# Four edits to a one-core layer kernel: where the first projection starts, how per-head rows are spread, who forms the memory weights' low parts, and in which order parts are made

## The chip, the cores and the metric

The kernel runs on one NeuronCore of one Trainium2 chip. The metric is device time in microseconds (us), from the start to the end of one execution. The engines are TensorE (PE in the profile; PEld is its weight load), VectorE (DVE), ScalarE (ACT), GpSimd (POOL) and SyncE (SP, which here only issues transfers). Each runs its own instruction stream in order; semaphores join them.

## The reference

One layer is computed for 640 tokens: 512 of a prompt and 8 streams of 16. All data are fp32.

```python
n = rms(x, g_norm_mix)                   # n = x * rstd * g
proj = n @ w_in                          # 50 column tiles of 128: glu 8, r/k/v 24, low-rank 2, gates 16
u = proj[:512] * sigmoid(proj[512:1024]) # conv branch: causal depthwise conv of 31 taps, layernorm, silu
pm = pr + (pr_prev - pr) * mu_shift      # token shift, then the RWKV-7 recurrence over r, w, k, v, kk, a
y = (y - mean) * rsqrt(var + eps)        # per head of 64 channels, then * ln_x_g + ln_x_b
y = y + bonus * v;  rwkv_out = (y * g) @ w_o_rwkv     # bonus: one value per head and token
h = x + (gates * (conv_out, rwkv_out)) @ w_out
mk, mv = rms(mem, g_mem) @ w_k_mem, rms(mem, g_mem) @ w_v_mem      # 256 memory tokens
h = h + cross_attention(rms(h, g_norm_x) @ w_q_x, mk, mv) @ w_o_x
h = h + (silu(n3 @ w_gate) * (n3 @ w_up)) @ w_down;   y_out = rms(h, g_norm_final)
```

## The kernel before

**Tiles and slots.** Activations lie with channels on the 128 partitions and 640 tokens along the row (8 tiles of 128 channels). All weights come as 174 slots of 128x1024 (one tile of 128 output channels, 8 input tiles), in an order fixed in SLOTS: glu 8, rkv 24, lora 2, gate 16, conv 8, orwkv 8, out 8, mk 8, mv 8, q 8, ox 8, then three thirds of the feed-forward (f0 16, d0 8, f1 16, d1 8, f2 12, d2 8).

**Split products.** A dense product is made in fp32r, a form that TensorE takes in one pass, from high and low parts: `hi = fp32r(a)`, `lo = a - hi`, and hi*lo + hi*hi + lo*hi. For each slot SP loads `raw` (load_slots, line 297), ScalarE makes `whi` (hi_part, L306) and GpSimd makes `wlo` (lo_part, L317). Each is double buffered by the slot's parity. `dense` (L339) then issues 8 input tiles x 3 products x 2 halves of 320 tokens, 48 matmuls, into PSUM tile `ps[0]` or `ps[1]`. The high part of slot m waits until the products of slot m-2 are done (`mm_done`), since it overwrites their weights. Activations are split in the same way: VectorE writes a normalised tile (`normed_tile`, L398), ScalarE its high part (`high_tile`, L359) and GpSimd its low part (`low_tile`, L408). A plain fp32 matmul, also used in the kernel, takes four passes, and the trace records it as two entries.

**Start.** SP loads x, the constants, two slots and `wmask`. ScalarE squares the 8 tiles of x (L353), TensorE sums them with fp32 matmuls (L380), ScalarE takes the root (L355), VectorE the reciprocal (L388). Only then are the 8 tiles normalised, and the glu slots start tile by tile (`split=("xl_ready", 0)`). Glu slots come in pairs, value then gate. After a pair ScalarE makes tanh of the gate (L954) and VectorE multiplies it in (L1196 to L1200), and `ps[0]` is held until then. During rkv VectorE also carries the taps of the depthwise conv (L1226).

**Behind the recurrence.** The recurrence (L451 on TensorE) ends near 871 us. Then TensorE forms head means (L1679) and sums of squares (L1632), ScalarE a root and VectorE a reciprocal, `rstd16`, one row per head. For each of 8 tiles TensorE spreads `rstd16` and the bonus `bon` from 16 rows to 128 with `erow2`, and makes the output gate with `gup` (L1691: three fp32 products, 6 matmuls). VectorE does five operations on them (L1365 to L1376); ScalarE and GpSimd split the result for the orwkv slots (L1071, L1555).

**Memory slots.** mk and mv multiply by 256 memory tokens, so a slot is only 24 matmuls. ScalarE makes whi, evacuates PSUM (L1096) and, during mk, makes the high parts of the query's input; GpSimd makes wlo of the slots and the low parts of the query's input; `raw` has two buffers.

**ox and feed-forward.** In ox each iteration makes the weight's high part and then waits for the activation's tile, and so does GpSimd. In the f loops ScalarE makes whi of slot n0+1 at the top of an iteration, waits for VectorE, makes tanh (L1161), whi of n0+2, waits again, and copies the high part of the hidden tile (L1164); GpSimd mirrors this.

## Time and profile before

| | us |
|---|---|
| median of three runs | 1875.26 (1873.01 to 1877.08) |
| the profiled execution | 1871.7, its span 1870.0 |
| PE busy | 1676.8 |
| DVE, POOL, ACT busy | 835.1, 598.7, 457.6 |
| start to first rkv product | 117.9 |
| spread stage | 896.4 to 963.6 |
| memory slots | 1101.5 to 1172.1 |
| ox and f0 | 1310.9 to about 1492 |

The profile is read from what bounds a stage: where PE has no gap the number of matmuls and the granted clock set its length; where it has gaps, the row after a gap names what released it. A duration in a row is from an instruction's start to its end, and includes time in which it could not proceed. The granted clock of a window is 1.00 at 2.4 GHz and 0.50 at 1.2 GHz.

### The profile page before, as it was taken

Reading aid. Unit: us, or ns where it says so; the run is one execution under the profiler, and the core shown is the slowest. Engines: PE = TensorE matmul, PEld = TensorE weight load, DVE = VectorE, ACT = ScalarE, POOL = GpSimd, SP = SyncE. Lnnn points to the kernel's source line nnn. Section 1 sums busy time; section 2 is a strip of 40 time slices with the busy share of each in tenths; the row PEclk is TensorE's granted clock in tenths of the full one; section 3 lists DMA queues with packets and bytes.
Section 4 is the critical chain, followed back from the end, with each engine's and each line's share of the span. In section 5 each row is a group of like instructions: output and inputs, shape, how many; then the busy total and the mean of one; then the engine's idle time right before and its main releaser. Section 6 shows DMA issues by size and latency. Waiting matters only on the chain.

```text
span 1870.0 us, 41094 instructions
## 1 busy us (share of the span) xinstructions
PE 1676.8 (90%) x17220; PEld 1536.1 (82%) x17220; DVE 835.1 (45%) x1153; ACT 457.6 (24%) x665; POOL 598.7 (32%) x372
## 2 busy tenths in 40 slices
PE   4889999998669999998888887987999999999996
PEld 3889999997229999996468877962999999999995
DVE  2149999622785555555442562023332212211237
ACT  3222222234441111111112223242233312221221
POOL 2335442136460000000125357310444434443442
PEclk8899999999659999999569899998999999999998
DMA  3222225224100000204003223335122222222222
GB/s 113 67 68 67 79 78 81 86 99 140 41 1 4 4 4 4 49 9 164 20 13 123 89 68 123 135 152 236 56 69 77 67 79 68 79 73 73 76 78 82
DMA packets 54716, 139.96 MB, mean 75 GB/s; under 512 B 22192, under 2 KB 24752, under 8 KB 52560
## 3 DMA queue, kind: packets, MB, share of 16 engines
q1 hardware_dynamic: 53328, 133.08, 22.1%
q0 software_dynamic: 1280, 5.24, 0.7%
q8 instruction: 91, 1.49, 0.3%
q14 instruction: 17, 0.14, 0.0%
HBM read 125.32 MB, written 12.99 MB: 74 GB/s over the span
## 4 chain that ended last, share of the span: by engine, by line
PE 75%; DVE 10%; issue 5%; POOL 5%; ACT 3%; DMA 1%; SPq 0%; DVEq 0%; POOLq 0%; ACTq 0%; PEldq 0%
PE ps L339 51%; PE ps L451 15%; POOL wlo L317 3%; PE ps L1691 3%; PE ps L1632 1%; PE ps L380 1%; DVE x L764 1%; PE ps L1740 1%; DMA kc<-in_kc 1%; DVE p_L L1322 1%; DVE acc L1226 1%; PE ps L1679 1%; DMA wmask<-in_wmask 1%; PE ps L1652 0%; DVE ar L1342 0%
## 5 line engine op out<-in xcount | busy, mean ns | idle before, releaser
L317 POOL TENSOR_TENSOR wlo<-raw,whi 128x1024 fp32r<-128x1024 f32 x166 | 404.4, 2436 | 448.0 <-ACT whi L306 447.7
L306 ACT ACTIVATE whi<-raw 128x1024 fp32r<-128x1024 f32 x174 | 183.3, 1053 | 176.6 <-PE ps L339 167.0
L339 PE MATMUL ps<-xnl,whi 128*128 128x320 f32 x800 | 187.1, 316 | 23.8 <-POOL xnl L408 12.2
L339 PE MATMUL ps<-xnh,whi 128*128 128x320 f32 x800 | 185.6, 314 | 0.0
L339 PE MATMUL ps<-xnh,wlo 128*128 128x320 f32 x800 | 185.6, 314 | 0.0
L339 PE MATMUL ps<-fnl,whi 128*128 128x320 f32 x704 | 162.8, 312 | 6.0 <-POOL wlo L317 6.0
L339 PE MATMUL ps<-fnh,whi 128*128 128x320 f32 x704 | 160.4, 309 | 0.0
L339 PE MATMUL ps<-fnh,wlo 128*128 128x320 f32 x704 | 160.3, 309 | 0.0
L339 PEld LDWEIGHTS ps<-xnl,whi 128*128 128x128 f32 x800 | 136.4, 192 | 27.7 <-DVE up L1200 10.5
L1555 POOL TENSOR_TENSOR yol<-po,yoh 128x640 fp32r<-128x640 f32 x8 | 12.3, 1538 | 394.2 <-ACT yoh L1071 394.2
L339 PEld LDWEIGHTS ps<-xnh,wlo 128*128 128x128 f32 x800 | 137.0, 192 | 0.0
L339 PEld LDWEIGHTS ps<-xnh,whi 128*128 128x128 f32 x800 | 136.5, 192 | 0.0
L339 PEld LDWEIGHTS ps<-fnl,whi 128*128 128x128 f32 x704 | 116.9, 188 | 10.3 <-POOL wlo L317 9.9
L339 PEld LDWEIGHTS ps<-fnh,wlo 128*128 128x128 f32 x704 | 117.7, 188 | 0.0
L339 PEld LDWEIGHTS ps<-fnh,whi 128*128 128x128 f32 x704 | 117.6, 188 | 0.0
L1226 DVE SCALAR_TENSOR_TENSOR acc<-up,vec,acc 128x512 f32<-128x512 f32 x240 | 116.1, 550 | 0.0
L1409 DVE TENSOR_TENSOR ht<-ht,ps 128x640 f32 x40 | 32.8, 821 | 159.7 <-PE ps L339 159.7
L451 PE MATMUL ps<-x,td 64*64 64x64 f32 x1472 | 82.7, 219 | 3.7 <-DVE td L756 3.1
L339 PE MATMUL ps<-hdl,whi 128*128 128x320 f32 x352 | 80.6, 310 | 1.3 <-POOL wlo L317 1.2
L764 DVE TENSOR_TENSOR x<-ps,x 128x512 f32<-128x512 f32 (+1 forms) x92 | 58.2, 633 | 51.1 <-PE ps L451 50.6
L339 PE MATMUL ps<-hdh,whi 128*128 128x320 f32 x352 | 80.2, 309 | 0.0
L339 PE MATMUL ps<-hdh,wlo 128*128 128x320 f32 x352 | 80.1, 309 | 0.0
(301 smaller groups left out, 3362.7 us busy)
## 6 DMA issues: line engine op xcount, KB each, us to landing
raw<-in_slots SPq DMA_DIRECT2D x174, 512.0 KB, 3.5
kc<-in_kc SPq DMA_DIRECT2D x4, 2048.0 KB, 8.4
vc<-in_vc SPq DMA_DIRECT2D x8, 1024.0 KB, 8.3
xin<-in_x SPq DMA_DIRECT2D x4, 640.0 KB, 6.1
tmp_g<-tmp POOLq DMA_DIRECT2D x8, 320.0 KB, 2.5
tmp_m<-pr POOLq DMA_DIRECT2D x8, 320.0 KB, 4.3
m1t<-tmp_m SPq DMA_DIRECT2D x1, 2560.0 KB, 12.9
t2t<-tmp_g SPq DMA_DIRECT2D x1, 2560.0 KB, 18.8
```

Source lines behind the costliest of these rows:

```text
L306: nc.scalar.activation(whi[s][:].rearrange("p a b -> p (a b)"), raw[s][:], ACT.Copy).then_inc(S["w_hi"], 1)
L317: on.tensor_tensor(wlo[s][:].rearrange("p a b -> p (a b)"), raw[s][:], whi[s][:].rearrange("p a b -> p (a b)").bitcast(F32), ALU.subtract) ...
L339: last = nc.tensor.matmul(cut(ps[s], h, n), a[:, k, :], b[:, k, h * w:(h + 1) * w], start=(k == 0 and q == 0), stop=(k == k_tiles - 1 and ...
L380: last = nc.tensor.matmul(cut(ps[2], h, n), const("mean_d"), bufs[0][k % 2][:, h * w:(h + 1) * w], start=(k == 0), stop=(k == DT - 1))
L451: last = nc.tensor.matmul(out[h], lhsT[h], rhs[h], start=start, stop=stop)
L764: tt(x, bank(g, 0)[:, :].rearrange("p (n t c) -> p n t c", n=2, t=4)[:, n], x, ALU.add).then_inc(S["x_new"], 1)
L1226: return nc.vector.scalar_tensor_tensor(out=dst, in0=src, scalar=v1("w_dw", tap + TAPS * j), in1=dst, op0=ALU.mult, op1=ALU.add)
L1322: done(nc.vector.tensor_tensor_scan(p_L[s][:], smask[:], p_l[s][:], 0.0, ALU.mult, ALU.add))
L1409: nc.vector.tensor_tensor(tile_of(ht, 2 * i + s), tile_of(ht, 2 * i + s), span(ps[s]), ALU.add)\
L1632: last = nc.tensor.matmul(cut(ps[3], h)[0:16, :], const("head_sum")[:, 16 * j:16 * j + 16], src[:, h * HALF:(h + 1) * HALF], start=(j == 0 ...
L1679: last = nc.tensor.matmul(cut(ps[j % 2], h), hmean[:], ar[:, j, 1, h * HALF:(h + 1) * HALF], start=True, stop=True)
L1691: last = nc.tensor.matmul(cut(ps[b], h), w, src[:, h * HALF:(h + 1) * HALF], start=True, stop=True)
```

## The change

1. **First slots without the root.** The glu slots multiply by x*g, split into `x0h` and `x0l` (VectorE now makes the low part), with the fp32 sums of squares between their products; each glu result is multiplied by `rstd` as it leaves PSUM. The normalised tiles for rkv are made two per glu pair. SP loads `vec` and `cst` first, then two tiles of x, two slots and the rest. Only these two constants are waited for at the start, and the conv history no longer waits for the normalised tiles. The glu loops are unrolled.
2. **One-pass spreads.** `rstd` and the bonus are held as 48 rows (high part in rows 0 to 15, low part in 32 to 47, zeros between) and spread by one fp32r product each; `gup` stays fp32, now into `ps[2]` and `ps[3]` in turn. VectorE has four operations per tile instead of five, and waits for each product by itself. It makes two small parts before the first tile; GpSimd clears rows and rounds `erow48`.
3. **Memory slots' low parts on VectorE**, four `raw` buffers, high parts made two slots ahead, and the query's input split by VectorE and ScalarE, one tile per two slots.
4. **Weights' parts first.** In ox, f and d the parts of the weights are made one slot further ahead, and before the activation's parts.

```diff
@@ sync, start
-            for k in range(DT // 2):
+            sp.dma_start(vec[:], io["vecs"]).then_inc(S["consts_in"], 16)
+            sp.dma_start(cst[:], io["consts"]).then_inc(S["consts_in"], 16)
+            sp.dma_start(xin[:, 0:2, :], io["x"][:, 0:2, :]).then_inc(x_in[0], 16)
+            load_slots(sp, 0, 2)
+            for k in range(1, DT // 2):
                 sp.dma_start(xin[:, 2 * k:2 * k + 2, :], io["x"][:, 2 * k:2 * k + 2, :]).then_inc(x_in[k], 16)
...
@@ vector, start
+            for k in range(DT):
+                dve.wait_ge(x_in[k // 2], 16)
...
+                nc.vector.tensor_scalar(xnf[k % 2][:], xin[:, k, :], v1("g_norm_mix", k), None, ALU.mult).then_inc(S["x0_ready"], 1)
+                dve.wait_ge(S["x0_ready"], k + 1)
+                dve.wait_ge(S["x0h_ready"], k + 1)
+                nc.vector.tensor_tensor(x0l[:, k, :], xnf[k % 2][:], x0h[:, k, :].bitcast(F32), ALU.subtract).then_inc(S["x0l_ready"], 1)
+            stats_dve(dve, 0, n_bufs)
...
+            for i in range(CT):
+                dve.wait_ge(S["mm_done"], 2 * i + 3)
+                dve.wait_ge(psum_free[0], i + 1)
+                nc.vector.tensor_tensor(ug, span(ps[0]), rstd[:], ALU.mult).then_inc(S["ug_ready"], 1)
+                dve.wait_ge(S["ug_ready"], 3 * i + 1)
+                dve.sem_inc(psum_free[0], 1)
+                normed_tile(dve, 0, 2 * i, 0, lambda k: xin[:, k, :], "g_norm_mix", n_bufs)
+                dve.wait_ge(S["mm_done"], 2 * i + 4)
...
+                nc.vector.tensor_tensor(tmp[1][:, 0:NT], span(ps[1]), rstd[:], ALU.mult).then_inc(psum_free[1], 1)
+                normed_tile(dve, 0, 2 * i + 1, 1, lambda k: xin[:, k, :], "g_norm_mix", n_bufs)
                 dve.wait_ge(S["glu_gate"], i + 1)
@@ scalar, start
+            for i in range(cnt // 2):
+                if i:
+                    hi_part(act, i, n0 + 1)
                 hi_part(act, i, n0 + 2)
...
+                act.wait_ge(psum_free[1], i + 2)
+                nc.scalar.activation(tmp[0][:, 0:NT], tmp[1][:, 0:NT], ACT.Tanh, scale=0.5).then_inc(S["glu_gate"], 1)
+                for k in (2 * i, 2 * i + 1):
+                    high_tile(act, 0, k, k % 2, xnh, n_bufs)
@@ gpsimd, start
+            for i in range(CT):
                 lo_part(pool, i, 1)
                 lo_part(pool, i, 2)
...
+                for k in (2 * i, 2 * i + 1):
+                    low_tile(pool, 0, k, k % 2, xnh, xnl, n_bufs)
@@ tensor, start
+            dense(pe, "glu", x0h, x0l, part=(0, 2), split=("x0l_ready", 0), inside=square_sum)
...
+            dense(pe, "glu", x0h, x0l, part=(2, 6))
+            pe.wait_ge(S["xl_ready"], DT)
             dense(pe, "rkv", xnh, xnl)
@@ vector, spreads
+                nc.vector.scalar_tensor_tensor(out=y, in0=y, scalar=v1("ln_x_g", j), in1=span(ps[0]), op0=ALU.mult, op1=ALU.mult)\
...
                 nc.vector.tensor_tensor(bv[:], vt[:, j, :], span(ps[1]), ALU.mult).then_inc(S["post_dve"], 1)
...
+                nc.vector.scalar_tensor_tensor(out=y, in0=y, scalar=v1("ln_x_b", j), in1=bv[:], op0=ALU.add, op1=ALU.add)\
...
+                nc.vector.tensor_tensor(po[j % 2][:], y, span(ps[2 + j % 2]), ALU.mult).then_inc(S["po_ready"], 1)
@@ scalar, memory slots
+            for m in range(MK, MQ):
+                n = m - MK
+                if m + 2 <= MQ:
+                    memory_hi(act, m + 2)
+                act.wait_ge(S["mm_done"], m + 3)
...
+                if n % 2:
+                    high_tile(act, 2, n // 2, (n // 2) % 2, hnh, n2_bufs)
@@ vector, memory slots
+            for m in range(MK, MQ):
+                n = m - MK
+                if m + 2 <= MQ:
+                    memory_lo(dve, m + 2)
+                if n % 2:
+                    normed_tile(dve, 2, n // 2, (n // 2) % 2, lambda k: ht[:, k, :], "g_norm_x", n2_bufs)
+                elif n:
+                    query_low(n // 2 - 1)
+            query_low(DT - 1)
@@ scalar, ox and f
+            hi_part(act, 0, n0 + 1)
             with act.Fori(0, 4) as i:
                 for s in range(2):
-                    hi_part(act, i, n0 + s + 1)
+                    hi_part(act, i, n0 + s + 2)
                     high_tile(act, 3, 2 * i + s, s, fnh, n3_bufs)
...
-                    hi_part(act, i, n0 + 1)
                     act.wait_ge(psum_free[0], i + (n0 // 2 + 2))
                     nc.scalar.activation(fth[:], fgt[:], ACT.Tanh, scale=0.5).then_inc(S["ft_ready"], 1)
                     hi_part(act, i, n0 + 2)
+                    hi_part(act, i, n0 + 3)
```

## Rows read from the trace of the kernel before

**Rows 1.** The page: busy time by engine, and the chain that ended last.
```profile
PE 1676.8 (90%) x17220; PEld 1536.1 (82%) x17220; DVE 835.1 (45%) x1153; ACT 457.6 (24%) x665; POOL 598.7 (32%) x372
PE 75%; DVE 10%; issue 5%; POOL 5%; ACT 3%; DMA 1%; SPq 0%; DVEq 0%; POOLq 0%; ACTq 0%; PEldq 0%
```

**Rows 2.** Windows by stage; the first row names the columns.
```profile
core 0: us, PE busy (x) PEld busy (x) DVE busy (x) ACT busy (x) POOL busy (x), PEclk, DMA share, GB/s
36.55:48.65 12.10, 9.94 (x34) 9.17 (x35) 8.65 (x6) 3.61 (x5) 7.47 (x5) 0.50 0.00 0
117.89:287.00 169.11, 169.11 (x1153) 169.11 (x1154) 159.90 (x214) 39.42 (x69) 82.30 (x93) 1.00 0.28 74
896.30:963.60 67.30, 56.49 (x96) 29.30 (x96) 29.80 (x41) 5.55 (x8) 10.75 (x7) 0.50 0.00 0
963.60:972.70 9.10, 9.06 (x51) 9.10 (x52) 0.00 (x0) 1.28 (x2) 3.89 (x2) 0.80 0.19 58
1099.60:1172.10 72.50, 55.09 (x388) 51.58 (x389) 23.65 (x10) 28.29 (x40) 51.80 (x24) 0.93 0.33 106
1381.60:1485.50 103.90, 100.39 (x672) 98.55 (x672) 23.10 (x29) 33.40 (x35) 44.71 (x21) 1.00 0.21 71
1556.30:1669.00 112.70, 112.70 (x764) 111.62 (x763) 26.41 (x32) 27.14 (x32) 50.08 (x24) 1.00 0.22 70
```

**Rows 3.** The chain in order of time: start us, us, what.
```profile
5.74 9.64 DMA wmask<-in_wmask
101.18 14.36 PE ps L339 x96
308.29 1.23 DVE wlo L317
```

**Rows 4.** Timeline, start: start us, us, engine line op, tiles, [idle before, releaser].
```profile
28.05 0.80 ACT L355 ACTIVATE std<-ps,cst 128x640 f32<-128x640 f32 x1
28.88 4.15 DVE L388 RECIPROCAL rstd<-std 128x640 f32<-128x640 f32 x1 [13.08 <-ACT std L355]
116.31 0.49 DVE L1196 TENSOR_SCALAR tmp<-tmp 128x640 f32<-128x640 f32 x1 [15.18 <-ACT tmp L954]
```

**Rows 5.** Timeline, spread stage: one tile's operations on four engines.
```profile
900.95 2.50 PE L1691 MATMUL ps<-sgd,gup 128*128 128x320 f32 x4
905.67 0.83 DVE L1372 TENSOR_TENSOR ar<-ar,bv 128x640 f32<-128x640 f32 x1
907.38 0.74 ACT L1071 ACTIVATE yoh<-po 128x640 fp32r<-128x640 f32 x1 [15.22 <-DVE po L1376]
908.30 1.53 POOL L1555 TENSOR_TENSOR yol<-po,yoh 128x640 fp32r<-128x640 f32 x1 [349.10 <-ACT yoh L1071]
```

**Rows 6.** Timeline: one VectorE operation beside GpSimd, and with GpSimd idle.
```profile
1811.64 3.03 DVE L1418 TENSOR_TENSOR sqc<-ht 128x640 f32 x1 [0.25 <-DVE ht L1409]
1809.16 4.82 POOL L317 TENSOR_TENSOR wlo<-raw,whi 128x1024 fp32r<-128x1024 f32 x2
1328.57 0.82 DVE L1418 TENSOR_TENSOR sqc<-ht 128x640 f32 x1
```

**Rows 7.** Timeline, mk and mv slots; last row: the page's transfers of raw.
```profile
1132.87 0.38 PE L339 MATMUL ps<-meml,whi 128*128 128x256 f32 x1 [2.36 <-POOL wlo L317]
...
1135.72 0.28 PE L339 MATMUL ps<-memh,wlo 128*128 128x256 f32 x1
...
1150.26 1.06 ACT L306 ACTIVATE whi<-raw 128x1024 fp32r<-128x1024 f32 x1 [0.50 <-ACT mvt L1096]
1151.40 2.37 POOL L317 TENSOR_TENSOR wlo<-raw,whi 128x1024 fp32r<-128x1024 f32 x1 [2.17 <-ACT whi L306]
raw<-in_slots SPq DMA_DIRECT2D x174, 512.0 KB, 3.5
```

**Rows 8.** Timeline, feed-forward: f0's second slot on PE, and f0's loop on ACT.
```profile
1381.60 0.56 PE L339 MATMUL ps<-fnl,whi 128*128 128x320 f32 x2 [2.16 <-POOL wlo L317]
1391.56 1.28 ACT L306 ACT_TABLE_LOAD   x1
```

More of the change, by code:

```diff
@@ L186, in program @@
         hnl = at("hnl", W_O + T20, [P, DT, NT], F32R)
+        raw4 = [*raw, at("raw2", W_O + 15360, [P, D]), at("raw3", W_O + 2 * T20 + 24 * KB, [P, D])]
         T8 = 4 * DT * NMEM
@@ L288, in program, with load_memory_slots, memory_hi, memory_lo @@
         block = ctx.enter_context(nc.Block())
+        MK, MQ = SLOTS["mk"][0], SLOTS["q"][0]
+        def load_memory_slots(sp):
+            for m in range(MK + 2, MQ + 1):
+                n = m - MK
+                if n >= 4:
+                    sp.wait_ge(S["w_lo"], m - 3)
+                sp.dma_start(raw4[n % 4][:], io["slots"][m]).then_inc(mem_raw_in[n % 4], 16)
+            sp.wait_ge(S["w_lo"], MQ - 2)
+            sp.dma_start(raw[1][:], io["slots"][MQ + 1]).then_inc(raw_in[1], 16)
+        def memory_hi(act, m):
+            n = m - MK
+            if n < 2:
+                act.wait_ge(raw_in[m % 2], 16 * (m // 2) + 16)
+            else:
+                act.wait_ge(mem_raw_in[n % 4], 16 * ((n - 2) // 4) + 16)
+            act.wait_ge(S["mm_done"], m + 1)
+            nc.scalar.activation(whi[m % 2][:].rearrange("p a b -> p (a b)"), raw4[n % 4][:], ACT.Copy).then_inc(S["w_hi"], 1)
+        def memory_lo(dve, m):
+            dve.wait_ge(S["w_hi"], m + 1)
+            dve.wait_ge(S["w_lo"], m)
+            nc.vector.tensor_tensor(wlo[m % 2][:].rearrange("p a b -> p (a b)"), raw4[(m - MK) % 4][:],
+                                    whi[m % 2][:].rearrange("p a b -> p (a b)").bitcast(F32), ALU.subtract).then_inc(S["w_lo"], 1)
         def load_slots(sp, lo, hi):
@@ L1562, in _ @@
                         .then_inc(S["mgl_ready"], 1)
-            for stage in ("out", "mk", "mv", "q"):
+            for stage in ("out", "q"):
                 n0 = SLOTS[stage][0]
+                if stage == "q":
+                    pool.wait_ge(S["w_lo"], n0 + 1)
                 with pool.Fori(0, 4) as i:
@@ L1600, in _, with square_sum @@
             pe.sem_inc(S["mm_done"], 2)
-            pe.wait_ge(S["consts_in"], 64)
-            norm_pe(pe, 0, n_bufs)
-            dense(pe, "glu", xnh, xnl, split=("xl_ready", 0))
+            pe.wait_ge(S["consts_in"], 32)
+            def square_sum(s, k):
+                if s:
+                    return
+                pe.wait_ge(S["sq_ready"], k + 1)
+                for h in range(2):
+                    last = nc.tensor.matmul(cut(ps[2], h), const("mean_d"), sq[k % 2][:, h * HALF:(h + 1) * HALF],
+                                            start=(k == 0), stop=(k == DT - 1))
+                last.then_inc(S["sq_summed"] if k < DT - 1 else S["ms_ready"], 1)
+            dense(pe, "glu", x0h, x0l, part=(0, 2), split=("x0l_ready", 0), inside=square_sum)
+            pe.wait_ge(S["ms_ready"], 1)
+            pe.sem_inc(S["sq_summed"], 1)
+            dense(pe, "glu", x0h, x0l, part=(2, 6))
+            pe.wait_ge(S["xl_ready"], DT)
             dense(pe, "rkv", xnh, xnl)
@@ L1625, in _ @@
             conv_mean()
-            dense(pe, "gate", xnh, xnl, part=(12, 2), inside=((1, 0), conv_variance))
+            dense(pe, "gate", xnh, xnl, part=(12, 2), inside=lambda s, k: conv_variance() if (s, k) == (1, 0) else None)
             dense(pe, "gate", xnh, xnl, part=(14, 2))
```

201 lines of the change are left out of this document (120 added, 81 removed).

## The prediction

> **What bounds the kernel now.** I read the page first: PE is busy 90% of the span and 75% of the chain that ended last is PE [rows 1]. So time can come back in three ways only: fewer TensorE passes, gaps between products, or work at the lower clock. The windows by stage show where each lies [rows 2]. In rkv (117.89 to 287.00) PE has no gap: 1153 matmuls in 169.11 us at clock 1.00, 7.05 us a slot. That is the price of a full slot everywhere below, and two glu slots in the chain take 14.36 us with the tail of the last product [rows 3]. In the spread stage PE is busy 56.49 of 67.30 us at clock 0.50. In the memory slots it is busy 55.09 of 72.50. In f0 it is busy 100.39 of 103.90, while f1 has no gap in 112.70 us for the same 16 slots (14.1 us a pair). And the rkv products begin only at 117.89. The edits sit at exactly these places. The sum is made against the profiled execution, 1871.7 us (span 1870.0); the median of the runs is 1875.26, 3.6 above it.
>
> **Part 1, first slots.** Before, all constants are waited for until wmask lands at 5.74 + 9.64 = 15.4 us [rows 3]. 4.77 MB come in by then, at about 400 GB/s once flowing. Now vec, cst, two tiles of x and slot 0 (1.56 MB) are needed: about 4 us at that rate behind 3 us of issue and latency, so 7 us. ScalarE makes whi (1.06 [rows 7]) and the first square, and TensorE begins at 8.9. Per tile of slot 0 VectorE multiplies (0.5, as L1196 [rows 4]), ScalarE rounds (0.74 [rows 5]), VectorE subtracts (0.83 [rows 5]), and hand-overs are some 0.07 each: 2.3 us. PE needs 6 matmuls plus two fp32 ones. At the low clock a fp32 pair is 2.3 us (2.50 with its tail [rows 5]) and six fp32r (320 columns at 1.2 GHz, 0.267) are 1.6, together 3.9; at full clock 1.9. I take two cold tiles and then VectorE's pace: slot 0 ends near 27. Slot 1 cannot start sooner than its low part: last high part at 25.3, whi 1.06, GpSimd 2.4 [rows 7], so 29. The root (table load 1.28 [rows 8], 0.80) and the reciprocal (4.15 [rows 4]) now run beside slot 1 and rstd is there at 33, before slot 1 ends at 36.2: **the root is hidden**. What is late next is GpSimd. After a pair ends (time 0) VectorE scales the gate (0.9), ScalarE makes tanh (to 1.65) and two high parts (to 3.1) and only then whi of the slot after next (to 4.2); GpSimd has two low parts of 1.54 queued before that slot's wlo, which ends at 8.0, or 8.8 if a VectorE product gets in between. The slot in between is over at 7.05. So a pair costs 15.1 to 15.9, I take 15.5: three pairs end at 36.2 + 46.5 = 82.7. A wait is added before rkv: scale, tanh, high part, two low parts, 6.3 us in all. The products start at 89.0 instead of 117.9, and the first slot behind that gap is cold: the first orwkv slot, behind a gap, took about 8.9 us against 7.05 (window 963.60 to 972.70, clock 0.80 [rows 2]), so 1.9 goes. VectorE, 159.90 of 169.11 us busy in rkv [rows 2], is not made later: its first token shift waits for ScalarE some 9 us behind the products' start, when the leftover of glu (6.5 us after the last pair) and the conv's first taps (4.8) are over. The history's transfers now lie in SP's queue between slots 3 and 4, 5 us of issue, and slot 4 is wanted 8 us after them. **Part 1: 28.9 - 1.9 = 27 us**; bounds 19 (slot 0 cold throughout, eight tiles of 3.9) and 33 (pairs at 14.1, a short gap).
>
> **Part 2, spreads.** Before, a tile takes 7.97 us: six fp32 matmuls at the low clock, then VectorE's first operation. Two of three products become single pass: at the low clock 2 x 0.53 + 2.27 = 3.3 us, at full clock half. Ahead of the first tile VectorE has a copy and a subtraction more, 1.5 us with hand-overs; GpSimd's clearing and the four transfers behind it end ten microseconds before the head means want them; the extra bonus operation lies beside GpSimd's last product before the recurrence, and both cost nothing (up to 1.5 us each if that cover is gone). The first tile ends near 902.4. From there VectorE's four operations are 0.74 + 0.74 + 0.86 + 0.86 = 3.2 us, so without more VectorE and TensorE would both give 3.3 a tile. But GpSimd's low part (0.95 us behind a tile's end, 1.53 long [rows 5]) meets VectorE's third operation, which reads two SBUF tiles. The same kind of operation on VectorE takes 3.03 us while GpSimd's wlo runs and 0.82 alone [rows 6]: it stands until GpSimd is through. So operation three goes at 2.5 instead of 1.6 after the last tile's end, and a tile costs 4.1. The last ends at 902.4 + 7 x 4.1 = 931.1, orwkv starts 0.5 later, at 931.6 instead of 963.6. **Part 2: 32 us**; bounds 37 (3.35 a tile) and 28.
>
> The Trainium skill (SBUF — State Buffer, "Who interferes with whom") states that VectorE with two SBUF inputs and GpSimd reading SBUF exclude each other for a whole instruction, and whoever is first goes first. It speaks against parts 2 and 4; the 3.03 against 0.82 [rows 6] agrees. Without that rule and row part 2 would be 37.
>
> **Part 3, memory slots.** A slot's 24 matmuls start 0.124 apart, from 1132.87 to 1135.72 [rows 7], and are followed at 2.9 us by the next; I take 2.87. 16 slots at this price are 46, and the stage takes 70.6 (1101.5 to 1172.1, nearly the window of [rows 2]). In mv two slots take 7.7 us: the transfer of raw (3.5 [rows 7], 4.0 from wlo's end to whi's start), whi 1.06, wlo 2.37 [rows 7]. Four buffers take the transfer off this loop, and VectorE makes a low part in 1.23 [rows 3] with GpSimd idle. What is late then: in every second iteration ScalarE waits for a normalised tile. From slot m's end: whi 1.15, low part 1.3, tile 0.85, high part to 4.1, then the next whi 1.1, low part 1.3: slot m+3 at 6.5 instead of 5.75. Once settled the loop is 0.8 + 1.1 + 1.3 + 2.87 = 6.1 a pair. Slot 3 ends at 1113.7 on the old clock of the trace, six pairs of 6.2 follow, 1150.9 instead of 1172.1. **Part 3: 21 us**; bounds 24 (PE's own 2.87) and 15 (7.1 a pair, the old loop less only part of the transfer).
>
> **Part 4, order of parts.** f0 takes 103.90 for 14 slots that f1 does in 98.6: the table load of 1.28 [rows 8] stands ahead of whi at the loop's head. Now it stands ahead of tanh, where ScalarE waits anyway: 5.3 us. ox gives 51.1 - 49.3 = 1.8. f0's second slot waited 2.16 for wlo [rows 8], and that goes, but GpSimd's wlo now starts just ahead of VectorE's scaling in ox, which by [rows 6] then waits some 2.4 us, and TensorE waits for the sum of squares in the middle of f0's first slot: nothing left, between -1.2 and +2.5. d2's first slots give 0.2 (-1 to 0.8). **Part 4: 7.5 us**; bounds 3 and 10.5.
>
> **The sum.** 27 + 32 + 21 + 7.5 = 87.5. 1871.7 - 87.5 = 1784.2, and 3.6 up to the runs' median: **1788 us**.
>
> **Rivals.** (a) *VectorE and GpSimd collide more than I counted, and slot 0 stays cold.* PE was 82% busy between 36.55 and 48.65 and was held at 0.50 [rows 2], and slot 0 will be about as busy. That costs 8 us in part 1, 3 in part 2 (4.5 a tile), 3 in part 3, 2 in part 4: 1804. (b) *They don't collide at all and TensorE sets the pace:* part 1 31, part 2 37, part 3 24, part 4 10.5, 102.5 in all: 1773. Against it stands the 3.03 of [rows 6]. (c) *The edit doesn't do what it says in part 1:* VectorE, 95% busy in rkv, gives the head start back, since the conv must be finished before the gates' middle. Then 27 go: 1815. For it: its busy share; against it: its work in rkv starts with the products and moves with them. (d) *Slower:* the 6.3 us gap before rkv leaves TensorE at the low clock, as in the spread stage, where 84% busy did not raise it in 67 us [rows 2]. A full slot then takes 48 x 0.267 = 12.8 us, 5.8 more. From 15 cold slots on the whole gain is eaten; 24 cost 139, 1927 us. Against it: orwkv's first slot was back at full clock within itself [rows 2].
>
> **How the numbers follow.** Forecast 0.58, (a) 0.2, (b) 0.14, (c) 0.06, (d) 0.01, and 0.01 for a gain so eaten that nothing is left. The parts' own bounds sum to gains of 65 to 104.5; that gives 1771 to 1810, which takes in (a) and most of (b), and leaves out (c) and (d). About 0.2% is what a measurement of this kernel can tell from no change. Faster 0.98, same 0.01, slower 0.01.
>
> **What the profile of the changed kernel would show.** Part 1: first product near 9 to 11 us, rstd beside slot 1, gaps of about 1 us before the slots 3, 5 and 7, a gap of 6 us before rkv, its first product at 87 to 91. Part 2: a tile every 4.1 us with L1372's successor standing at GpSimd's low part; every 3.3 speaks for (b). Part 3: 6.1 us a pair, GpSimd idle, no wait for raw. Part 4: f0 at 14.1 a pair, and a wait for the sum of squares in f0's first slot. My number is wrong if VectorE shows up as the bound in rkv, if slot 0 lasts over 25 us, or if the memory slots are paced by a transfer.

## The result, and the profile after the change

The changed kernel takes **1785.3 us** (median of 4 runs, 1784.9 to 1786.1), against 1875.3 for the kernel before on the same chip: a ratio of **0.952, 95% interval 0.951 to 0.954**. A second measurement of the same code on another occasion gave 1786.3 (5 runs, 1783.6 to 1788.9; 0.953, 0.951 to 0.954). The forecast was 1788, range 1771 to 1810.

The page of the profiled execution (span 1783.7 us; busy time, share of the span, instructions; then the granted TensorE clock in tenths in 40 slices):

```profile
PE 1628.9 (91%) x17188; PEld 1513.3 (85%) x17188; DVE 892.6 (50%) x1196; ACT 459.2 (26%) x670; POOL 569.2 (32%) x353
PEclk9999999999659999999779999998999999999997
```

PE lost 47.9 us of work and 38.4 us of gaps against [rows 1], with 32 matmuls fewer; DVE took over work and POOL gave some up. Where the 86.3 us of span went is read from the time between the first products of neighbouring stages in the timelines of the two executions (`again` is the second profile of the changed kernel, explained below):

| stage, from first product to first product | before | after | again | gain |
|---|---|---|---|---|
| start, to rkv | 117.89 | 92.06 | 92.36 | 25.8 |
| rkv, conv, preparation, to the recurrence | 441.56 | 443.14 | 443.93 | -1.6 |
| recurrence, to the head means | 312.38 | 314.48 | 314.34 | -2.1 |
| head means and spreads, to orwkv | 91.81 | 59.36 | 59.39 | 32.5 |
| orwkv, to out | 76.56 | 77.16 | 77.03 | -0.6 |
| out, to the memory slots | 60.64 | 60.42 | 61.32 | 0.2 |
| mk and mv, to the query slots | 71.35 | 49.69 | 51.45 | 21.7 |
| query and attention, to ox | 138.69 | 140.05 | 138.74 | -1.4 |
| ox, to f0 | 60.18 | 56.41 | 56.41 | 3.8 |
| f0, to d0 | 121.60 | 116.16 | 117.59 | 5.4 |
| d0, f1, d1, f2, d2, the end | 377.34 | 374.77 | 374.64 | 2.6 |

All four parts show as gains in their own stages. Four stages that no gain was claimed for became longer by 5.7 us together.

**The start**, timeline of the changed kernel (start us, us, engine line op, tiles, [idle before, releaser]):

```profile
8.06 1.28 ACT L342 ACT_TABLE_LOAD   x1 [8.06 <-DMA raw<-in_slots]
9.36 1.06 ACT L342 ACTIVATE whi<-raw 128x1024 fp32r<-128x1024 f32 x1
10.49 2.35 POOL L353 TENSOR_TENSOR wlo<-raw,whi 128x1024 fp32r<-128x1024 f32 x1 [8.05 <-ACT whi L342]
12.90 2.50 PE L1716 MATMUL ps<-sq,cst 128*128 128x320 f32 x4 [12.90 <-POOL wlo L353]
47.38 0.56 PE L375 MATMUL ps<-x0l,whi 128*128 128x320 f32 x2 [1.27 <-POOL wlo L353]
92.06 0.90 PE L375 MATMUL ps<-xnl,whi 128*128 128x320 f32 x2 [6.15 <-POOL xnl L444]
```

The first PE work starts at 12.90, not at the predicted 8.9: slot 0 lands at 8.06, a table load of 1.28 then stands ahead of whi, and the first sum of squares is queued behind the wait for slot 0's low part. Three pairs follow at 15.6 us with a gap of 1.25 to 1.27 ahead of slots 3, 5 and 7, and 6.15 ahead of rkv.

**The spreads**, timeline, one tile and the end:

```profile
883.25 0.90 PE L1813 MATMUL ps<-rstd,erow 48*128 48x320 f32 x2
885.43 1.54 POOL L1664 TENSOR_TENSOR yol<-po,yoh 128x640 fp32r<-128x640 f32 x1 [2.48 <-ACT yoh L1125]
886.04 1.60 DVE L1453 SCALAR_TENSOR_TENSOR ar<-ar,vec,bv 128x640 f32<-128x640 f32 x1
887.04 0.90 PE L1813 MATMUL ps<-rstd,erow 48*128 48x320 f32 x2
890.06 1.61 DVE L1453 SCALAR_TENSOR_TENSOR ar<-ar,vec,bv 128x640 f32<-128x640 f32 x1
909.04 0.87 PE L375 MATMUL ps<-yol,whi 128*128 128x320 f32 x2 [2.96 <-DVE po L1459]
```

VectorE's third operation starts inside GpSimd's low part (885.43 to 886.97) and ends 0.67 behind its end: 1.60 instead of 0.89 in the first tile, where no low part runs. The pitch is 4.02. TensorE works at the low clock with 3.79 a tile.

**The memory slots**, timeline of VectorE's low parts:

```profile
1053.96 1.23 DVE L323 TENSOR_TENSOR wlo<-raw,whi 128x1024 fp32r<-128x1024 f32 x1 [0.65 <-ACT whi L317]
1057.77 1.23 DVE L323 TENSOR_TENSOR wlo<-raw,whi 128x1024 fp32r<-128x1024 f32 x1 [1.78 <-ACT whi L317]
1060.64 1.23 DVE L323 TENSOR_TENSOR wlo<-raw,whi 128x1024 fp32r<-128x1024 f32 x1 [0.92 <-ACT whi L317]
1064.42 1.23 DVE L323 TENSOR_TENSOR wlo<-raw,whi 128x1024 fp32r<-128x1024 f32 x1 [1.75 <-ACT whi L317]
1066.40 1.23 DVE L323 TENSOR_TENSOR wlo<-raw,whi 128x1024 fp32r<-128x1024 f32 x1
```

The fifth row, four slots on, is at 1066.40, 12.44 behind the first, and in the settled part four slots take 12.34: 6.17 a pair where mv took 7.7 (its low parts on GpSimd 2.37 [rows 7]). Every wait names ScalarE's high part, none a transfer; the fifth low part has no wait.

**The feed-forward**, timeline around the last ox slot and in d2:

```profile
1294.11 2.41 POOL L353 TENSOR_TENSOR wlo<-raw,whi 128x1024 fp32r<-128x1024 f32 x1 [1.24 <-ACT whi L342]
1294.25 2.62 DVE L429 TENSOR_SCALAR xnc<-ht,vec 128x640 f32 x1 [0.33 <-DVE ht L1492]
1298.52 1.34 PE L410 MATMUL ps<-sqc,cst 128*128 128x320 f32 x4 [2.06 <-DVE sqc L1503]
1724.45 0.56 PE L375 MATMUL ps<-hdl,whi 128*128 128x320 f32 x2 [1.20 <-POOL hdl L1695]
```

The waits of the old f0 loop are gone (14.08 a pair, before 14.85). In their place stand a VectorE operation that a low part holds for 2.62 us, as the 3.03 of [rows 6] did, and a wait of 2.06 for the sum of squares in f0's first slot. One wait of 1.20 for the hidden tile's low part stands late in d2 (last row).

### The profile page after: what moved, and what is told of

Its sections match the earlier page's. It is cut to its first block, busy times and chain, and to the rows that moved or that the text cites. A ratio compares the mean times of both kernels' runs of the same rounds, so it can differ in the third digit from the quotient of the medians.

```text
span 1783.7 us, 40832 instructions
## 1 busy us (share of the span) xinstructions
PE 1628.9 (91%) x17188; PEld 1513.3 (85%) x17188; DVE 892.6 (50%) x1196; ACT 459.2 (26%) x670; POOL 569.2 (32%) x353
## 4 chain that ended last, share of the span: by engine, by line
PE 55%; issue 19%; DVE 10%; POOL 10%; ACT 3%; DMA 1%; POOLq 0%; DVEq 0%; SPq 0%; ACTq 0%; PEldq 0%
PE ps L375 33%; PE ps L487 15%; POOL wlo L353 7%; POOL hdl L1695 2%; PE ps L1753 1%; DVE x L800 1%; PE ps L1874 1%; DMA kc<-in_kc 1%; DVE p_L L1396 1%; DVE ar L1453 1%; DVE acc L1300 1%; PE ps L1801 1%; PE ps L1773 1%; DVE ar L1416 1%; PE ps L1883 0%
## 5 line engine op out<-in xcount | busy, mean ns | idle before, releaser
L353 POOL TENSOR_TENSOR wlo<-raw,whi 128x1024 fp32r<-128x1024 f32 x150 | 382.7, 2551 | 555.1 <-ACT whi L342 554.7
L342 ACT ACTIVATE whi<-raw 128x1024 fp32r<-128x1024 f32 x158 | 166.7, 1055 | 282.7 <-PE ps L375 275.5
L375 PE MATMUL ps<-xnl,whi 128*128 128x320 f32 x672 | 154.5, 311 | 7.5 <-POOL xnl L444 6.1
L375 PE MATMUL ps<-xnh,wlo 128*128 128x320 f32 x672 | 153.7, 310 | 0.0
L375 PE MATMUL ps<-xnh,whi 128*128 128x320 f32 x672 | 153.6, 310 | 0.0
L375 PEld LDWEIGHTS ps<-xnl,whi 128*128 128x128 f32 x672 | 113.1, 189 | 8.3 <-issue 6.4
L375 PEld LDWEIGHTS ps<-xnh,whi 128*128 128x128 f32 x672 | 112.9, 189 | 0.0
L375 PEld LDWEIGHTS ps<-xnh,wlo 128*128 128x128 f32 x672 | 112.8, 189 | 0.0
```

Source lines behind the costliest of these rows:

```text
L342: nc.scalar.activation(whi[s][:].rearrange("p a b -> p (a b)"), raw[s][:], ACT.Copy).then_inc(S["w_hi"], 1)
L353: on.tensor_tensor(wlo[s][:].rearrange("p a b -> p (a b)"), raw[s][:], whi[s][:].rearrange("p a b -> p (a b)").bitcast(F32), ALU.subtract) ...
L375: last = nc.tensor.matmul(cut(ps[s], h, n), a[:, k, :], b[:, k, h * w:(h + 1) * w], start=(k == 0 and q == 0), stop=(k == k_tiles - 1 and ...
```

## The experiments

### Each part undone alone

The theory: the four parts are worth what their stages show and add up. The rival: they cover for one another.

> The changed kernel with its first part undone (the root again ahead of the first slots). Prediction's term: part 1 is worth 27, so 1785.3 + 27 = 1812. Reading of the two traces: its marks come 25.8 earlier at rkv and give about 1.6 back in a cold first rkv slot, which with the 0.9 that another part puts ahead of the recurrence makes 25, so 1810. If the short stretch at the low clock around 820 to 833 us inside the recurrence was brought by this part's timing, it is gone here and the time is 2.4 lower, 1808. Rival, the parts are not additive (each hides some of another's gain): the four undone kernels would stand by together clearly more or less than the 90 that lies between the two kernels.

> The changed kernel with its second part undone (spreads in two passes, bonus rows in one part, as before). Prediction's term 32, so 1817. Marks: 32.5 between the head means and orwkv, less two costs that the part has elsewhere, 0.9 ahead of the recurrence (the clearing and the second bonus operation) and 1.0 at the end of it (GpSimd's cast beside the new-keys multiplication): 30.6 net, so 1816. In the trace the L814 group with the 3.05 should be back to about 2.2 if the cast is its cause, and stay near 3 if it has another.

> The changed kernel with its third part undone (memory slots' low parts again on GpSimd, two raw buffers). Prediction's term 21, so 1806; by marks 21.3 less the 1.3 that the first key caches wait longer when this stage is shorter: 20, so 1805.3. Rival: if the memory slots were bound by TensorE or the transfers rather than GpSimd's low parts, undoing gives under 10, so below 1795.

> The changed kernel with its fourth part undone (the parts of the ox, f and d weights again behind the activation tile's). Prediction's term 7.5, so 1793. Marks: 11.8, so 1797, of which 1.6 is a first ox slot that ran warm after the change and cold before it by the clock's chance and not by the edit: if it is chance, 10.2 to 11.8 and 1795.5 to 1797. The stage that tells: f1 and f2 slots at 14.24 a pair here against 14.08 with the part, and f0 at 14.85 against 14.08.

The edits are the hunks of the diff that belong to a part, reversed. For example for the fourth:

```diff
-            lo_part(pool, 0, n0 + 1)
             with pool.Fori(0, 4) as i:
                 for s in range(2):
-                    lo_part(pool, i, n0 + s + 2)
+                    lo_part(pool, i, n0 + s + 1)
```

| without | median us | ratio to before, 95% | more than 1785.3 | its own stage | forecast |
|---|---|---|---|---|---|
| part 1 | 1808.0 | 0.965 (0.964 to 0.967) | 22.7 | to rkv 115.92, so 23.9; rkv's stage 1.5 less | 27 |
| part 2 | 1816.5 | 0.970 (0.968 to 0.972) | 31.2 | head means to orwkv 90.14, so 30.8 | 32 |
| part 3 | 1809.9 | 0.966 (0.965 to 0.968) | 24.6 | mk and mv 73.93, so 24.2 | 21 |
| part 4 | 1795.5 | 0.958 (0.956 to 0.960) | 10.2 | from ox to the end 559.12 for 547.34, so 11.8 | 7.5 |

The four differences sum to 88.7, and 90.0 lie between the two kernels' medians. These are medians of different occasions, and the kernel before had 1873.0 beside these four and 1875.3 beside the changed kernel, so each difference is uncertain by some 2 us; taken by the ratios instead, the parts are worth 24.9, 33.4, 26.8 and 10.9, 96.0 together, and by their own stages (with rkv's 1.5 taken off part 1) 22.4, 30.8, 24.2 and 11.8, 89.2 together. None of the three sums is clearly under 90, so the rival, that the parts cover for one another, falls. Against the forecast single sizes were off by 1 to 4 us.

u2's last new-keys group on VectorE took 2.19 us, as expected if GpSimd's cast makes the 3.05 (below). u3 came out at 1809.9 where 1805.3 was expected: its memory stage ran partly at the low clock. Part of what makes the sizes off is the next point.

In u1 the code up to rkv is that of the kernel before, but for GpSimd's clearing of rows, and yet this stage took 115.92 against 117.89. The difference lies in the first fifteen us of TensorE work (32 products of the sum of squares in 10.62 instead of 11.73) and in slot 0, whose 12 us were held at clock 0.50 before [rows 2] and had 0.62 in 35.2 to 49.0 here. Another stage shows it more plainly: the recurrence.

### A stretch at the low clock that comes and goes

| | after | again | u2 | u3 | e_ox | e_query | e_start | e_cast | before | u1 | u4 | e_glu | e_nolow | best |
|---|---|---|---|---|---|---|---|---|---|---|---|---|---|---|
| recurrence, us | 314.5 | 314.3 | 313.8 | 313.5 | 314.2 | 314.3 | 314.5 | 313.5 | 312.4 | 311.8 | 311.9 | 311.6 | 311.3 | 311.9 |

Two lengths, 311.3 to 312.4 and 313.5 to 314.5. Kernels u3, u4, e_ox, e_query and e_nolow have the same code as the changed kernel up to the end of the recurrence (they differ behind it), and fall into both groups. So it is not what the edits change inside the recurrence. Windows over the last 35 us of the recurrence show what differs (us, PE busy, PEld, DVE, ACT, POOL busy with counts, granted clock, DMA share, GB/s). The changed kernel:

```profile
814.68:821.68 7.00, 5.93 (x80) 4.04 (x76) 3.24 (x5) 0.00 (x0) 0.00 (x0) 1.00 0.01 2
821.68:828.68 7.00, 5.01 (x94) 5.01 (x96) 3.54 (x7) 0.00 (x0) 0.00 (x0) 0.57 0.44 150
828.68:835.68 7.00, 6.99 (x218) 6.75 (x216) 3.51 (x9) 2.13 (x7) 1.75 (x2) 0.94 0.38 108
```

and e_nolow:

```profile
811.84:818.84 7.00, 7.00 (x106) 5.04 (x104) 2.67 (x4) 0.00 (x0) 0.00 (x0) 1.00 0.01 2
818.84:825.84 7.00, 3.94 (x98) 3.32 (x96) 4.98 (x8) 0.00 (x0) 0.00 (x0) 1.00 0.09 30
825.84:832.84 7.00, 7.00 (x241) 6.89 (x239) 4.03 (x11) 1.70 (x5) 1.75 (x2) 1.00 0.64 199
```

In both PE is idle for some 3 us in this place, waiting for VectorE. In the one the products behind that are granted 0.57, in the other 1.00. Between the two lie u4 and `best`: a shorter stretch at the low clock (0.76 in 818.53 to 825.53 in `best`), and the shorter length. The same thing happens in f0, behind the wait of 2.06 us for the sum of squares. e_query, whose f0 stage took 117.60:

```profile
1290.52:1294.02 3.50, 3.50 (x26) 3.41 (x24) 2.85 (x2) 1.06 (x1) 2.25 (x2) 1.00 0.00 0
1294.02:1297.52 3.50, 1.44 (x7) 0.95 (x5) 2.15 (x3) 2.02 (x2) 1.99 (x2) 0.96 0.45 150
1297.52:1301.02 3.50, 3.50 (x15) 3.37 (x14) 2.30 (x1) 2.08 (x2) 0.08 (x1) 0.55 0.02 5
```

and the changed kernel, with 116.16:

```profile
1292.77:1296.27 3.50, 3.50 (x26) 3.42 (x24) 2.84 (x2) 1.06 (x1) 2.26 (x2) 1.00 0.00 0
1296.27:1299.77 3.50, 1.44 (x7) 0.94 (x6) 2.16 (x3) 2.02 (x2) 1.99 (x2) 1.00 0.50 150
1299.77:1303.27 3.50, 3.50 (x26) 3.50 (x25) 2.54 (x1) 2.08 (x2) 0.09 (x1) 1.00 0.02 5
```

The gap is the same to 0.01 us; behind it 15 products of a 3.5 us stretch run at 0.55, or 26 at full clock. That costs 1.44 us. To see whether this is decided in the execution, the changed kernel was profiled once more.

> The changed kernel as it is, profiled a second time. In the profiles so far several stages come in one of two lengths, with a stretch of some us at the low clock in the longer one: recurrence 311.3 to 312.4 or 313.5 to 314.5, head means to orwkv 57.7 or 59.3, f0 116.15 or 117.6. Theory: where the low stretch falls is decided within each execution and not by the edit, so this profile, of the same code, has at least one of these stages in the other length than the first (which had 314.48, 59.36 and 116.16), and the span differs by 1 to 3 us. Rival: the places are fixed by the code's own timing; then every stage is within 0.3 of the first profile.

Its span was 1787.2, 3.5 more than the first profile's (1 to 3 were expected). The f0 stage took 117.59 (first: 116.16) and the memory stage 51.45 (49.69), with the products ahead of it at clock 0.79 and 0.87 in 1040 to 1060, where the first profile has no low window. So the theory holds for f0 and the memory slots: the same code, another place of the low clock. The recurrence (314.34) and the stage behind it (59.39) took as long as in the first profile to within 0.15, but in the recurrence the low clock stood elsewhere. Three windows of `again`, 286.5 to 307.5 us behind the recurrence's first product, where the changed kernel's last two windows above and the one after them lie:

```profile
822.77:829.77 7.00, 5.46 (x142) 5.47 (x142) 4.16 (x9) 0.00 (x0) 0.94 (x1) 0.76 0.45 152
829.77:836.77 7.00, 5.84 (x186) 5.46 (x182) 3.82 (x11) 2.85 (x8) 1.98 (x2) 1.00 0.30 105
836.77:843.77 7.00, 6.36 (x44) 4.74 (x46) 2.48 (x9) 0.00 (x0) 0.00 (x0) 0.76 0.01 2
```

The granted clocks are 0.76, 1.00 and 0.76, where the first profile has 0.57, 0.94 and 1.00 (835.68 to 842.68): two shorter stretches in place of one, for the same length of the stage. So there too one program gives different places. That one program gives both lengths of the recurrence was not seen; the kernels of equal code above speak for it. What decides it within an execution was not found.

### What sets the start

> The changed kernel with one order more: in the glu loop the parts of the next pair's first slot are made ahead of the activation's tiles on ScalarE and GpSimd. Theory: the gaps of 1.25 us ahead of glu slots 3, 5 and 7, which end on GpSimd's low part, come from this order alone; they go, and rkv starts 3.8 us earlier (88.3 instead of 92.1). Rival: the pairs are held by the slot itself (GpSimd's two low parts and two tile subtractions a pair, or the raw transfers) and the gap only moves; then rkv stays at 91 to 92, or the wait turns up in the gap of 6.1 ahead of rkv.

```diff
                 nc.scalar.activation(tmp[0][:, 0:NT], tmp[1][:, 0:NT], ACT.Tanh, scale=0.5).then_inc(S["glu_gate"], 1)
+                if i + 1 < cnt // 2:
+                    hi_part(act, i + 1, n0 + 1)
                 for k in (2 * i, 2 * i + 1):
                     high_tile(act, 0, k, k % 2, xnh, n_bufs)
```

(the line was at the loop's head before; on GpSimd likewise). 1782.4 us (1781.6 to 1783.0). The three gaps are gone from the timeline, and the only one left in the glu slots behind slot 1 is

```profile
87.74 0.90 PE L375 MATMUL ps<-xnl,whi 128*128 128x320 f32 x2 [6.15 <-POOL xnl L444]
```

rkv starts 4.3 us earlier than in the first profile of the changed kernel. The order was the cause of the gaps, and the rival falls. Of the 4.3 about 1.3 were lost again in rkv's first slots (rkv up to the conv's first statistics 272.11 us; 270.82 and 271.23 in the two profiles of the changed kernel), where the clock comes up later or sooner.

> The changed kernel with the first square and its sum ahead of slot 0's parts, so that ScalarE's 1.28 us table load runs while the slot is still on its way. Theory: the table load and the wait of the sums behind slot 0's low part are what put the first main product at 12.9 instead of 8.9; the first low part then starts about 1.3 us earlier, first main product at 11.6, and everything after is 1.3 to 2.5 earlier. Rival: the transfer of raw slot 0, which landed at 8.0, sets it alone, or the statistics' chain (x tiles, squares) sets the end of slot 1; then under 0.5 is won at rkv.

```diff
-            hi_part(act, 0, 0, first=True)
             for k in range(DT):
                 act.wait_ge(x_in[k // 2], 16)
 ...
                 nc.scalar.activation(sq[k % 2][:], xin[:, k, :], ACT.Square).then_inc(S["sq_ready"], 1)
+                if k == 0:
+                    hi_part(act, 0, 0, first=True)
```

On TensorE the first sum of squares is issued ahead of slot 0's first product. 1786.2 us (1784.3 to 1789.6), no gain. The timeline:

```profile
8.60 2.47 PE L1717 MATMUL ps<-sq,cst 128*128 128x320 f32 x4 [8.60 <-ACT sq L990]
9.48 2.35 POOL L353 TENSOR_TENSOR wlo<-raw,whi 128x1024 fp32r<-128x1024 f32 x1 [7.04 <-ACT whi L342]
10.14 2.37 DVE L1251 TENSOR_TENSOR x0l<-xnf,x0h 128x640 fp32r<-128x640 f32 x1 [3.20 <-ACT x0h L994]
12.66 0.87 PE L375 MATMUL ps<-x0l,whi 128*128 128x320 f32 x2 [1.58 <-DVE x0l L1251]
```

TensorE now does begin at 8.60, and the first main product comes at 12.66 instead of 14.73, but VectorE's first x0l waits beside GpSimd's wlo (2.37 instead of 0.83), the tiles go at VectorE's pace of about 2.2 from there, as in the changed kernel, and rkv starts only 0.95 earlier, which the clock took back. Expected were 1.3 to 2.5: the table load and the queued sums were real, and worth 1.

### The spreads' pitch, and GpSimd's cast

> The changed kernel with GpSimd's low part in the spreads cut to 32 of the 640 columns; ScalarE fills the low tile with a plain copy first, so the output is not the reference's. Theory: the tile pitch of 4.02 us is VectorE's third operation (1.60 instead of 0.89) held up beside GpSimd's low part; without it the operation takes 0.9, VectorE needs 3.3, and the pitch falls to TensorE's own 3.79 at the low clock: 7 x 0.23 = 1.6 us less to orwkv. Rival of the prediction: TensorE at the low clock costs 3.3 a tile, so the pitch falls to 3.3 to 3.4 and 4.5 are won. Rival two: ScalarE's extra copy takes GpSimd's place as the holder, pitch stays at 4.0.

```diff
                 nc.scalar.activation(yoh[:, j, :], po[j % 2][:], ACT.Copy).then_inc(S["yh_ready"], 1)
+                nc.scalar.activation(yol[:, j, :], po[j % 2][:], ACT.Copy).then_inc(S["yh_ready"], 1)
 ...
-                nc.gpsimd.tensor_tensor(yol[:, j, :], po[j % 2][:], yoh[:, j, :].bitcast(F32), ALU.subtract)
+                nc.gpsimd.tensor_tensor(yol[:, j, 0:32], po[j % 2][:, 0:32], yoh[:, j, 0:32].bitcast(F32), ALU.subtract)
```

This kernel leaves out GpSimd's low part for 608 of the 640 columns, and so does not compute the layer. 1782.2 us (1781.3 to 1782.9). Timeline:

```profile
884.21 0.90 PE L1814 MATMUL ps<-rstd,erow 48*128 48x320 f32 x2
886.80 0.91 DVE L1454 SCALAR_TENSOR_TENSOR ar<-ar,vec,bv 128x640 f32<-128x640 f32 x1
888.01 0.90 PE L1814 MATMUL ps<-rstd,erow 48*128 48x320 f32 x2
```

The operation takes 0.91, and the pitch is 3.79, TensorE's. From the first tile's last VectorE operation to the eighth's are 26.54 us; 28.15 in the changed kernel. So the collision is real and costs 1.6 us, not the 5 that lie between the prediction's 32 and its upper bound of 37: with the collision gone TensorE is next at 3.79, and 3.3 was never to be had at this clock. ScalarE's extra copy did not take GpSimd's place, so the second rival falls too.

The Trainium skill (SBUF — State Buffer, "Who interferes with whom") states that a VectorE instruction with two SBUF inputs contends with a GpSimd instruction that reads SBUF. The third operation has two such inputs, and the trace agrees: 1.60 us beside the low part, 0.91 without.

> The changed kernel with GpSimd's cast of the spread rows kept back until the last stream block of the recurrence is read. Theory: the last new-keys group on VectorE takes 2.19 us again (3.05 beside the cast), and TensorE's products of it follow the ones before by 2.4 instead of 3.2 us: 0.9 less. Rival: the slower group costs nothing on the path, as where the cast starts 1.6 us into the group (two of the runs so far: 2.97 and 2.98 for the group, and the products at 2.36): then the stretch to the head means is as long as in those. If the low clock in the 14 us before it were the cast's or the clearing's doing, it goes too (2 us); if chance, it comes or stays away whatever is done.

```diff
             await_(pool, S["gup_in"], 64)
+            await_(pool, S["y_ready"], 2 * NCH + 4)
             nc.gpsimd.tensor_copy(erow48[:], erows[:]).then_inc(S["erow_ready"], 1)
```

1784.1 us (1783.6 to 1785.4). In the changed kernel the cast begins with the last new-keys group; here the group stands alone. First the changed kernel, then e_cast:

```profile
836.05 3.05 DVE L814 TENSOR_SCALAR kt<-ud,cst 128x256 f32<-128x256 f32 x8 [3.43 <-ACT ud L698]
836.08 1.04 POOL L1661 CAST erow<-erows 48x1024 fp32r<-48x1024 f32 x1 [4.93 <-DMA hmean<-in_hmean]
838.15 5.18 PE L487 MATMUL ps<-kt,bkd 64*64 64x256 f32 x46 [1.87 <-issue]
```

```profile
835.21 2.19 DVE L814 TENSOR_SCALAR kt<-ud,cst 128x256 f32<-128x256 f32 x8 [3.56 <-ACT ud L698]
```

From the group's start to the head means are 13.63 us in the changed kernel and 12.78 here. In u4, where the cast came 1.56 us after the group's start, the group took 2.97 and the way was 12.77. Both theories were half right: the cast costs 0.85 us where it meets the group's first operation, for which TensorE waits, and nothing where it meets a later one. In u1, u4, e_glu and e_nolow, which have no long stretch at the low clock ahead of it, the group starts 299 us behind the recurrence's first product and the cast 1.5 to 1.8 us later, at no cost; in the changed kernel's first profile the group starts at 300.9 and the cast with it. So this 0.85 comes and goes with the timing as well. The stretch at the low clock stayed (recurrence 313.5), so the cast does not make it; u2, which has neither the cast nor the clearing, has it too (313.8).

### The memory slots' pitch

> The changed kernel with ScalarE's high tile of the query taken one slot later in the memory stage, so that its wait for VectorE's normed tile no longer stands ahead of the next slot's high part. Theory: the pair of memory slots is held by ScalarE's order and falls from 6.17 to VectorE's own work of about 5.75, 3.4 us over eight pairs. Rival: the pair is VectorE's or TensorE's and the order costs nothing: 6.1 to 6.2 a pair as before, no gain; or the later tile delays the low tile and the query slots, a loss of up to 1.

```diff
-                if n % 2:
-                    high_tile(act, 2, n // 2, (n // 2) % 2, hnh, n2_bufs)
+                if n and n % 2 == 0:
+                    high_tile(act, 2, n // 2 - 1, (n // 2 - 1) % 2, hnh, n2_bufs)
+            high_tile(act, 2, DT - 1, (DT - 1) % 2, hnh, n2_bufs)
```

1784.3 us (1784.0 to 1784.5). Timeline of VectorE's low parts:

```profile
1065.19 1.23 DVE L323 TENSOR_TENSOR wlo<-raw,whi 128x1024 fp32r<-128x1024 f32 x1 [0.86 <-ACT whi L317]
1068.07 1.23 DVE L323 TENSOR_TENSOR wlo<-raw,whi 128x1024 fp32r<-128x1024 f32 x1 [0.92 <-ACT whi L317]
1070.95 1.23 DVE L323 TENSOR_TENSOR wlo<-raw,whi 128x1024 fp32r<-128x1024 f32 x1 [0.86 <-ACT whi L317]
```

Every slot takes 2.88 us, 5.76 a pair, which is TensorE's own price (24 matmuls at 0.12). ScalarE's wait for the normalised tile was what held the pair at 6.17. The stage took 48.13 us; `again`, which had the same cold way into it (61.32 ahead of it in both), took 51.45: 3.3 less, as expected. Against the first profile's 49.69, without a low stretch, the same edit in `best` below shows 2.5. The total fell by only 1.0 to 2.0, because this execution also had the cold stretches in f0 and ahead of the memory slots.

### The order in ox

> The changed kernel with the ox slots' parts again behind the activation tiles', f and d slots as changed. Prediction: ox is worth 1.8 and the way into f0 nothing (-1.2 to +2.5), so 1785.3 + 1.8 = 1787.1. From the kernel with the whole fourth part undone: ox's eight slots 58.6 instead of 56.4, so +2.2, and VectorE's first operation on the next norm back from 2.62 to 0.56 because no low part runs beside it, which should give the way into f0 back up to 0.6. Together +1.6 to +2.2: 1787. Rival: the order at the head of f0 is what hides f0's first parts, and without it f0 starts later by more than 1.

```diff
-            hi_part(act, 0, n0 + 1)
             with act.Fori(0, 4) as i:
                 for s in range(2):
-                    hi_part(act, i, n0 + s + 2)
+                    hi_part(act, i, n0 + s + 1)
                     high_tile(act, 3, 2 * i + s, s, fnh, n3_bufs)
+            hi_part(act, 0, SLOTS["f0"][0] + 1)
```

1784.3 us (1782.9 to 1786.6), no slower than the changed kernel. Timeline:

```profile
1297.22 0.55 DVE L429 TENSOR_SCALAR xnc<-ht,vec 128x640 f32 x1 [0.33 <-DVE ht L1492]
1296.15 0.56 PE L375 MATMUL ps<-fnl,whi 128*128 128x320 f32 x2 [0.25 <-POOL wlo L353]
```

ox took 58.62 instead of 56.41, and f0 113.93 instead of 116.16: 172.55 for both together against 172.57. The operation on the next norm is back at 0.55 and the wait for the sum of squares is gone. What the new order wins inside ox it loses, to 0.02, at the door of f0. The expected 1.6 to 2.2 were wrong: the prediction's 1.8 for ox shows only inside ox, and the edit as a whole gives nothing.

### The four small edits together

> The four small edits together (glu order, first square first, cast kept back, query tile later). If each does by its theory what it should: 3.8 + 1.3 + 0.9 + 3.4 = 9.4 us less than 1785.3, so 1776. If only the glu order and the start do what they should, 1780. Rival: the gains run into each other (the statistics of slot 1 set rkv's start once the gaps are gone) and it ends at 1783 or above.

The edits of e_glu, e_start, e_cast and e_query in one. **1776.6 us** (5 runs, 1775.8 to 1779.0), ratio to before 0.948, interval 0.947 to 0.949, which does not touch the changed kernel's 0.951 to 0.954: some 9 us faster than it by the medians, as the first theory said (1776). rkv starts at 86.66, 5.4 earlier, the memory stage takes 47.23, 2.5 less, and the last new-keys group 2.19 us. It beats both kernels. The first theory's price of 3.8 for the glu order was too low (4.3) and that of the first square too high (0.95); the second theory, 1780, and the rival fall. Stage by stage the account is looser than the total. The spans of the profiled executions differ by 6.5: 5.4 at the start, 2.5 in the memory slots and 2.6 in the recurrence, where the changed kernel's 0.57 stands at 0.76 in the same place, less 2.3 between rkv and the recurrence and 2.2 in the query and attention. Since the group here starts as early as in the kernels in which the cast cost nothing (299.2 us behind the recurrence's first product), nothing shows that holding the cast back gave 0.9 in this kernel.

## Why the prediction was right, point by point

- **Part 1 (27).** Too large by 3 to 4 us: 25.8 by the first profile's stage, less 1.6 in rkv's first slot (predicted 1.9, window 92.06 to 99.20 at clock 0.75) is 24.2; undone alone 22.7. The step that failed is the first product at 8.9: the sum left out the table load (1.28) and the queue order on TensorE, and took slot 0 to land at 7. TensorE's first work came at 12.90 and the first main product at 14.73; slot 1 ended at about 39 (36.2). e_start, which changes both orders, gives back only 0.95 of these 2.8; in the changed kernel VectorE's first subtraction also took 1.75 beside GpSimd's low part, and what else makes the rest was not tested. The rest of the part held: VectorE's 2.17 a tile (2.3), the root and reciprocal hidden beside slot 1, pairs of 15.61 (15.5), a gap of 6.1 ahead of rkv (6.3), e_glu showing that the pair is GpSimd's and ScalarE's order.
- **Part 2 (32).** 32.5 by stage, 31.2 undone. The step that mattered, VectorE's third operation held by GpSimd's low part, is shown by e_nolow: 1.60 us beside it, 0.91 without, pitch 4.02 (predicted 4.1). TensorE's own price at the low clock was put too low, 3.3 for a measured 3.79: the pair of products that spreads the deviation starts 0.70 ahead of the next pair where 0.53 was taken, and the rest of a tile takes 3.09 where 2.80 was. So the upper bound of 37 could not be reached. Of the two costs put at nothing, the bonus operation and the clearing cost nothing that shows (from the first low-rank products to the recurrence 82.14 us, before 82.16), but the cast of the rows costs 0.85 when it meets the start of the last new-keys group.
- **Part 3 (21).** 21.7 by stage against the kernel before, 24.6 undone; the same GpSimd loop took 71.35 us in the kernel before and 73.93 in u3, which had four windows of 10 us at clock 0.83 in it and the kernel before three. The loop was right in its mechanism, ScalarE waiting for the normalised tile in every second slot, and in its price (6.1 to 6.2; measured 6.17). e_query confirms the bound of 24: 5.76 a pair without that wait.
- **Part 4 (7.5).** Too small: 11.8 by stage, 10.2 undone. f0's loop gave 5.4 (5.3 expected). ox gave 2.2 inside itself (1.8 expected), and e_ox shows that the same edit loses as much at the door of f0. The prediction had set this loss against the 2.16 that f0's second slot no longer waits, and put nothing; the two did cancel. Another 1.6 is a first ox slot that ran at clock 0.76 before and at 1.00 after, and is no merit of the edit; in u4 the f0 stage had the cold stretch in its place. The mis-sized term is what lies behind: f1's and f2's pairs were taken as free of gaps at 14.1 and take 14.23 with the old order (ScalarE's hdh at 1503.42, 1517.64 and 1531.88 in u4), 14.08 with the new one; with d2 that makes 2.6 us where 0.2 was put. The reading behind it was of a misplaced window: 1556.30 to 1669.00 [rows 2] begins one slot behind f1's first product (1549.12) and ends in d1, and f1's sixteen slots took 113.7 us, not 112.70. The part's terms as given, 5.3 + 1.8 + 0.2, make 7.3, not 7.5.
- **What the prediction had nothing for:** 4.1 us lost in stages it held unchanged. 1.3 is the wait for the first key cache (6.7 instead of 5.4): its transfer did not move forward as much as the work did. 0.85 is the cast, 0.6 a first orwkv slot at clock 0.71 instead of 0.82, and some 1.3 the stretch at the low clock in the recurrence. They cancelled the part 4 that was put too small.
- **The rivals.** (a) is false: slot 0 did not stay cold: two of its products take 0.46 us at 18.33, and 0.73 at 15.73. (b) is false as a mechanism: VectorE does wait beside GpSimd, 1.60 us for 0.91 in the spreads and 2.62 for 0.55 in ox. e_nolow shows what that costs in the spreads, 1.6. What kept part 3 from its 24 was ScalarE's order (2.5 to 3.3 by e_query and `best`) and no collision, and part 4 met (b)'s 10.5 by the pairs of f1 and f2. (c) is false: VectorE was 159.60 us busy of rkv's 170.84 and the head start stayed. (d) is false: rkv's clock was back within the first slot.

The account on the profiled executions: 24.2 + 32.5 + 21.7 + 11.8 + 0.2 - 4.1 = 86.3, where 87.5 stood. The errors were -2.8, +0.5, +0.7, +4.3, +0.2 and -4.1: the total came out nearer than its terms, and that is luck. The forecast of 1788 also holds 3.6 us for the way from the profiled execution to the median, which were not there in the changed kernel (1785.4 profiled, 1785.3 the median); they are most of what it lies too high.
